# Closing stage of a hybrid decoder trunk: one token tile summed on TensorE, low parts before weightings, stores before the branch, zeros in the opening

## What was changed

Opening: DVE first writes zeros into `pt`, and PE multiplies them 12 times (`NIDLE`, float32, 128 columns, into a bank that is overwritten later) before it waits for anything else. The first projection starts at the first low part; only its fourth matmul waits for the second.

End: tile 0 is no longer weighted on DVE. Two diagonal matrices `cw_diag` with tile 0's weights are made on DVE early in turn `LAST`, PE adds the residual of tile 0 by the identity at the start of that turn (`add_tokens`), and after the down matmuls the two rows of tile 0 by the diagonal matrices (`add_weighted_rows`). Tile 0's first kept product moves from behind the up matmuls to ahead of them. The tile that is loaded and weighted early is now tile 1. The low parts `yel` of the last turn come ahead of the weightings of tiles 2 and 3 on DVE. On SP, ACT and DVE the final steps come ahead of the branch; results stand in `yt[t][:, 1, :]` instead of `[:, 0, :]`. The orders become `SUMMED` = 0, 2, 3, 1 and `NORMED` = 0, 2, 1, 3. The body of the branch is changed so that it does the final steps again.

```diff
+        NIDLE = 12
-        SUMMED, NORMED = (0, 3, 2, 1), (0, 3, 1, 2)
+        SUMMED, NORMED = (0, 2, 3, 1), (0, 2, 1, 3)
+        EARLY_ROWS, LATE_ROWS = (1,), (2, 3)
...
-            load_results(range(1))
+            load_results(EARLY_ROWS)
             for w in last_down:
                 wait_reuse(0, w)
                 load_unit_no(w, 0, found)
-            load_results(range(1, NT))
+            load_results((0,) + LATE_ROWS)
             sp_e.wait_ge(S["flag_ready"], 1)
             most = sp_e.value_load(flag[0:1, 0:1], min_val=0, max_val=T)
+            def store_results(base):
+                for n, t in enumerate(NORMED):
+                    sp_e.wait_ge(S["fin_last"], base + n + 1)
+                    sp_e.dma_start(out_v[t], yt[t][:, 1, :]).then_inc(S["out_done"], 16)
+            store_results(0)
             with sp_e.If(most > SLOT):
...
-            for n, t in enumerate(NORMED):
-                sp_e.wait_ge(S["fin_last"], n + 1)
-                sp_e.dma_start(out_v[t], yt[t][:, 0, :]).then_inc(S["out_done"], 16)
+                store_results(NT)
+                sp_e.wait_ge(S["out_done"], 2 * (16 * NT))
             sp_e.wait_ge(S["out_done"], 16 * NT)
...
+            st.mark(dve.memset(pt[:, 0:2, :], 0.0))
...
-                        gather_results(1, range(1))
+                        for j in range(2):
+                            dve.tensor_scalar(cw_diag[:, j, :], ident[:, :], cw[:, j, 0:1], None, ALU.mult).then_inc(S["comb"], 1)
+                        gather_results(1, EARLY_ROWS)
...
-                            if k and b == 0:
-                                gather_results(1, range(1, NT - 1))
...
-            gather_results(1, range(NT - 1, NT))
+            gather_results(1, LATE_ROWS)
+            dve.wait_ge(S["gfin_in"], 16)
...
+                stt(halves(yt[t][:, 1, :]), total, stat[:, 2, t:t + 1], halves(gfin[:, :]), ALU.mult, ALU.mult).then_inc(S["fin_last"], 1)
...
+            added(2)
+            first_scaled(0)
+            added(3)
+            first_scaled(2)
+            first_scaled(1)
+            first_scaled(3)
             with dve.If(most[0] > SLOT):
...
-            added(3)
-            scaled(0)
-            scaled(3)
-            added(2)
-            scaled(1)
-            scaled(2)
...
+            pe.wait_ge(S["dve_step"], 1)
+            for n in range(NIDLE):
+                nc.tensor.matmul(bank[3][:, 0:P], pt[:, 0, :], pt[:, 1, :], start=True, stop=True)
             pe.wait_ge(S["consts"], 1)
...
-                        pe.wait_ge(S["xt_ready"], max(c + 1, 2))
+                        pe.wait_ge(S["xt_ready"], c + 1)
                         if c == KC // 2:
                             pe.wait_ge(S["split_ready"], 1)
                         for j in range(BJ):
+                            if c == 0 and j == 1:
+                                pe.wait_ge(S["xt_ready"], 2)
...
+            def add_tokens():
+                pe.wait_ge(S["xe"], (LAST + 1) * 2)
+                for b in range(2):
+                    nc.tensor.matmul(TOTALS[0][:, b, :], ident[:, :], x2[:, 0, b * T:(b + 1) * T], start=True, stop=False, skip_group_check=True)
+            def add_weighted_rows():
+                pe.wait_ge(S["comb"], 2)
+                pe.wait_ge(y_in[0], 64)
+                for b in range(2):
+                    for j in range(2):
+                        nc.tensor.matmul(TOTALS[0][:, b, :], cw_diag[:, j, :], yt[0][:, j, b * T:(b + 1) * T], start=False, stop=False,
+                                         skip_group_check=True)
...
+                    if isinstance(c, int) and i == LAST:
+                        add_tokens()
                     for kind, dst, done in ((0, bank[2], S["g_done"]), (1, bank[3], S["gu_done"])):
-                        w = [loaded(h, kind).rearrange("p (c f) -> p c f", f=FE) for h in halves]
                         if kind and isinstance(c, int) and i == 0:
                             pe.wait_ge(S["lg_in"], 1)
+                        if kind and isinstance(c, int) and i == LAST:
+                            pe.wait_ge(S["pick_ready"], KEPT)
+                            pe.wait_ge(S["y_lo"], 2)
+                            kept_products(0, 0, False, False)
+                        w = [loaded(h, kind).rearrange("p (c f) -> p c f", f=FE) for h in halves]
...
-                    if isinstance(c, int) and i == LAST:
-                        pe.wait_ge(S["pick_ready"], KEPT)
-                        pe.wait_ge(S["y_lo"], 2)
-                        kept_products(0, 0, True, False)
...
             expert_pass(0)
-            add_sum(0, 0, False)
+            add_weighted_rows()
```

More of the change, by code:

```diff
@@ L282, in hybrid_trunk @@
         toks = sb(moe, "toks", [NPAIR + 1], I32)
+        cw_diag = sb(moe, "cw_diag", [2, P])
         moe.close()
@@ L407, in hybrid_trunk, with weighted_no @@
         ADDED = NT // 2
-        SUMMED, NORMED = (0, 3, 2, 1), (0, 3, 1, 2)
+        SUMMED, NORMED = (0, 2, 3, 1), (0, 2, 1, 3)
+        EARLY_ROWS, LATE_ROWS = (1,), (2, 3)
+        WEIGHTED = EARLY_ROWS + LATE_ROWS
+        def weighted_no(n, t):
+            return 2 * WEIGHTED.index(t) if n == 1 else 2 * len(WEIGHTED) + 2 * t
         def halves(row):
@@ L1038, in _, with final_norm @@
             expert_pass(0)
[L1039 to L1042, removed]
+            def final_norm(n, t, total, base):
+                act.activation(halves(yt[t][:, 1, :]), total, ACT.Square, accum_out=stat[:, 0, t:t + 1]).then_inc(S["sq_done"], 1)
+                act.wait_ge(S["sq_done"], base + n + 1)
+                act.activation(stat[:, 1, t:t + 1], stat[:, 0, t:t + 1], ACT.Sqrt, bias=eps[:, 0:1], scale=1.0 / D).then_inc(S["root"], 1)
             act.preload_act_table(ACT.Sqrt)
@@ L1047, in _ @@
                     act.wait_ge(S["c_ps"], SUMMED.index(t) + 1)
-                    total = TOTALS[t]
+                    final_norm(n, t, TOTALS[t], 3 * NT)
                 else:
[L1050 to L1054, removed]
+                    act.wait_ge(S["comb"], 2 + t - ADDED + 1)
+                    final_norm(n, t, halves(yt[t][:, 0, :]), 3 * NT)
+            with act.If(most[0] > SLOT):
+                act.preload_act_table(ACT.Silu)
+                with act.Fori(1, PASSES) as c:
+                    expert_pass(c)
+                act.wait_ge(S["c_ps"], 2 * NT)
+                act.preload_act_table(ACT.Sqrt)
+                for n, t in enumerate(NORMED):
+                    act.wait_ge(S["fin_last"], NT + n)
+                    final_norm(n, t, TOTALS[t], 4 * NT)
         @block.vector
@@ L1617, in _, with scaled, added, first_scaled @@
             expert_pass(0)
-            gather_results(1, range(NT - 1, NT))
+            gather_results(1, LATE_ROWS)
+            dve.wait_ge(S["gfin_in"], 16)
+            def scaled(t, total, root):
+                dve.wait_ge(S["root"], root)
+                st.link(dve.reciprocal(stat[:, 2, t:t + 1], stat[:, 1, t:t + 1]))
+                stt(halves(yt[t][:, 1, :]), total, stat[:, 2, t:t + 1], halves(gfin[:, :]), ALU.mult, ALU.mult).then_inc(S["fin_last"], 1)
+            def added(t):
+                dve.wait_ge(S["c_ps"], SUMMED.index(t) + 1)
+                for b in range(2):
+                    half = slice(b * T, (b + 1) * T)
+                    ins = dve.tensor_tensor(yt[t][:, 0, half], yt[t][:, 0, half], TOTALS[t][:, b, :], ALU.add)
+                ins.then_inc(S["comb"], 1)
+            def first_scaled(t):
+                scaled(t, TOTALS[t] if t < ADDED else halves(yt[t][:, 0, :]), NT + 2 + NORMED.index(t))
+            added(2)
[4 more added lines that the diff above has]
+            first_scaled(3)
             with dve.If(most[0] > SLOT):
-                dve.wait_ge(S["c_ps"], NT)
+                dve.wait_ge(S["comb"], 2 + NT - ADDED)
                 for t in range(NT):
[L1623 to L1629, removed]
+                    total = TOTALS[t] if t < ADDED else halves(yt[t][:, 0, :])
+                    dve.tensor_copy(halves(x2[:, t, :]), total).then_inc(S["rank_ready"], 1)
                 n = NT
@@ L1659, in _ @@
                 dve.wait_ge(S["c_ps"], 2 * NT)
[L1660 to L1678, removed]
-            added(3)
-            scaled(0)
-            scaled(3)
-            added(2)
-            scaled(1)
-            scaled(2)
+                for n, t in enumerate(NORMED):
+                    scaled(t, TOTALS[t], 2 * NT + 2 + n)
         @block.tensor
@@ L2053, in add_sum @@
             def add_sum(t, n, start):
-                pe.wait_ge(S["comb_in"], 2 * NT * n + 2 * t + 2)
+                pe.wait_ge(S["comb_in"], weighted_no(n + 1, t) + 2)
                 for b in range(2):
```

3 lines of the change are left out of this document (2 added, 1 removed).

## The program it belongs to

```python
xn = rms_norm(x, ffn_norm_g)
# each token picks one of 4 groups and in it two of 8 experts, with weights `combine`
for e in range(N_EXPERTS):                                   # 32 experts, width 256
    hid = jax.nn.silu(t @ w_expert_gate[e]) * (t @ w_expert_up[e])
    out = out + combine[:, e:e + 1] * (hid @ w_expert_down[e])
x = x + out.reshape(b, s, d)
return rms_norm(x, final_norm_g)
```

## Baseline

| | us |
|---|---|
| median of 3 runs | 727.65 |
| lowest and highest run | 726.57, 729.2 |
| the profiled execution's own time | 729.61 |
| its span in the trace | 727.7 |
| PE busy | 690.1 (95%) |
| DVE busy | 372.1 (51%) |
| ACT busy | 256.6 (35%) |

### One profiled run, no edit

The page is one execution under the profiler, slowest core; times in us unless marked ns, Lnnn a source line. Parts: engine busy times, 40 slices in busy tenths (PEclk is TensorE's granted clock), DMA queues, the critical chain, the costliest instruction groups (busy, mean ns, idle before and its releaser), DMA issues.

```text
span 727.7 us, 10026 instructions
## 1 busy us (share of the span) xinstructions
PE 690.1 (95%) x3935; PEld 511.0 (70%) x3935; DVE 372.1 (51%) x726; ACT 256.6 (35%) x426; POOL 80.0 (11%) x116
## 2 busy tenths in 40 slices
PE   5999999999999999999999999999999999998873
PEld 4888987877777777788888888665555555554542
DVE  5478996356676778755536214752413212112146
ACT  7332134466677776644224211220111111111113
POOL 2000922000000000100003000011111111121000
PEclk9999999999999999999999999999999999999997
DMA  7513144220222222295315598689999999999972
GB/s 234 174 60 116 59 125 145 72 73 2 73 73 73 73 73 73 89 381 166 109 36 218 220 375 341 274 327 381 403 418 420 402 419 419 418 420 418 419 301 118
DMA packets 60209, 163.52 MB, mean 225 GB/s; under 512 B 7846, under 2 KB 39667, under 8 KB 47868
## 3 DMA queue, kind: packets, MB, share of 16 engines
q1 hardware_dynamic: 54668, 150.71, 54.2%
q0 software_dynamic: 5488, 12.11, 4.4%
HBM read 154.64 MB, written 15.99 MB: 234 GB/s over the span
## 4 chain that ended last, share of the span: by engine, by line
PE 89%; DMA 4%; DVE 3%; ACT 2%; issue 1%; SPq 0%; POOLq 0%; DVEq 0%; ACTq 0%
PE psum L1696 30%; PE psum L2097 15%; PE psum L1792 12%; PE psum L2125 8%; PE psum L1971 6%; PE psum L1804 3%; DMA ring_z<-y_dram 3%; PE psum L2069 2%; PE psum L1817 1%; PE psum L1847 1%; DMA y_dram<-ye,slots 1%; DVE ring_x L1062 1%; PE psum L1930 1%; PE psum L1882 1%; PE psum L1870 1%
## 5 line engine op out<-in xcount | busy, mean ns | idle before, releaser
L1696 PE MATMUL psum<-xh,wh 128*128 128x512 f32 x256 | 99.9, 390 | 1.4 <-DVE xl L1062 1.4
L1696 PE MATMUL psum<-xl,wh 128*128 128x512 f32 x256 | 99.6, 389 | 0.0
L1696 PE MATMUL psum<-xh,wl 128*128 128x512 f32 x256 | 99.6, 389 | 0.0
L1065 DVE TENSOR_TENSOR wl<-raw,wh 128x1280 fp32r<-128x1280 f32 (+4 forms) x37 | 71.8, 1946 | 24.8 <-ACT wh L762 9.0
L1062 DVE SCALAR_TENSOR_TENSOR hid<-psum,rslot,act_g 128x256 f32<-128x256 f32 x17 | 8.2, 484 | 94.5 <-PE psum L2097 93.9
L1696 PEld LDWEIGHTS psum<-xh,wh 128*128 128x128 f32 x256 | 48.0, 188 | 11.6 <-DVE xl L1062 1.6
L1696 PEld LDWEIGHTS psum<-xh,wl 128*128 128x128 f32 x256 | 48.0, 188 | 10.1
L1696 PEld LDWEIGHTS psum<-xl,wh 128*128 128x128 f32 x256 | 48.1, 188 | 9.8
L1792 PE MATMUL psum<-xh,wh 128*128 128x512 f32 x128 | 52.2, 408 | 0.0
L1792 PE MATMUL psum<-xh,wl 128*128 128x512 f32 x128 | 50.1, 391 | 0.0
L1792 PE MATMUL psum<-xl,wh 128*128 128x512 f32 x128 | 49.9, 390 | 0.0
(11 more groups left out here) (376 smaller groups left out, 1446.1 us busy)
## 6 DMA issues: line engine op xcount, KB each, us to landing
raw<-in_w_gate SPq DMA_DIRECT2D x16, 1024.0 KB, 6.3
raw<-in_w_in SPq DMA_DIRECT2D x9, 1024.0 KB, 5.7
ring_w<-in_w_expert_up SPq DMA_DIRECT2D x9, 1024.0 KB, 18.8
ring_h<-in_w_expert_gate SPq DMA_DIRECT2D x8, 1024.0 KB, 20.1
ring_w<-in_w_expert_gate SPq DMA_DIRECT2D x6, 1024.0 KB, 20.7
ring_h<-in_w_expert_down SPq DMA_DIRECT2D x6, 1024.0 KB, 16.9
ring_e<-in_w_expert_down SPq DMA_DIRECT2D x6, 1024.0 KB, 18.5
ring_e<-in_w_expert_gate SPq DMA_DIRECT2D x6, 1024.0 KB, 15.7
```

What stands on the lines that cost most here:

```text
L1065: return dve.tensor_tensor(dst, src, hi.bitcast(F32), ALU.subtract)
L1696: last = nc.tensor.matmul(dst, a, b, start=start and n == 0, stop=stop and n == len(seq) - 1)
```

## Expected

PE, busy for 95% of the span, was taken as the bound. Opening -0.85, DVE's end -4.25 and SP's end +0.65 sum to -4.45, so 727.65 becomes 723.2 us; likeliest range 722.0 to 724.8, 8 in 10 within 721.6 to 725.4.

## Measured

The kernel now needs 0.61% less time.

The changed kernel took 724.1 us in the median of 11 runs (721.53 to 729.3), the kernel before 728.71 in 11 runs on the same chip (726.57 to 729.76). The ratio is 0.9939, with a 95% interval of 0.9922 to 0.9956: 4.4 us less (5.7 to 3.2). The profiled execution of the changed kernel took 724.1 itself, with a span of 722.2 against 727.7 before.

The account below looks back on a forecast made before the run.

Parts of the forecast that it names:

- The end on DVE: DVE's last stretch: -4.25 us, from 2.94 of jump, 2.64 of weighting, 0.5 of root waits, less 1.8 waiting for `yeh`.
- The roots: ACT's roots before DVE's final products: ready before they are wanted, for example tile 2 at 715.1, wanted at 716.1.
- Turn `LAST`: PE's last turn: `add_tokens` delays the gates by about 0.4 us; with the kept product's 0.93, just covered.
- The opening: Up to the first projection matmul: -0.85 us, 0.68 from starting one `xl` earlier and 0.17 from the zeros' early clock.
- The end on SP: After the last store's issue: SP's branch now follows the store and costs 0 to 0.65 us beyond its landing; 0.65 taken.
- 2.6 after issue: The last store on SP: a stored tile lands 2.6 us after its issue, so at 723.0.
- SP's jump costs more than DVE's: End on SP: jump at double, 5.74 us, so SP ends 2.87 later, gain 1.6, time 726.1; chance 0.10.
- The 3 us stay on DVE: End on DVE: idle stretch belongs to the place in the code, not the jump; gain 1.6, time 726.1; chance 0.06.
- SP jumps for nothing: End on SP: the jump costs nothing, as ACT's does; 722.55 us, inside the forecast, no separate chance given.
- Slower by the clock: PE from 699.5 us: idle time drops the clock to 1.2 GHz and it stays; time 736; chance 0.04.

Follow-up runs that it names:

- e3: The changed kernel with DVE's branch moved back ahead of the final sums and products; ratio 0.998 to the kernel before.
- e12: The same kernel as e5, profiled once more; one run, 730.15 us.
- e13: The same kernel as e6, profiled once more; one run, 725.97 us.
- e5: The changed kernel with tile 0 weighted on DVE again, without `add_tokens` and the diagonals, tile 1 weighted late; ratio 0.9997 to the kernel before.
- e2: The changed kernel without the zeros (no memset, no twelve matmuls); ratio 0.9943 to the kernel before.
- e1: The kernel before with only the opening of the change (zeros, start at the first low part); ratio 1.0004 to the kernel before.
- e4: The changed kernel with SP's branch put ahead of the four stores; ratio 0.9933 to the kernel before.
- e9: e4 without ACT's and DVE's branches and their bodies, PE's branch kept; ratio 0.9909 to the kernel before.
- e6: The changed kernel with the last turn's low parts behind the weightings of tiles 2 and 3 again; ratio 0.9999 to the kernel before.
- e11: e4 with the last tile's final product and store split into two halves of 512 columns; ratio 0.9947 to the kernel before.
- e7: The changed kernel with every branch and its block left out on all five engines; ratio 0.9933 to the kernel before.

## Looking back

### Why the prediction was right, and where it was off

The time, 724.1 by the median and 727.65 x 0.9939 = 723.2 by the ratio, lies in the predicted range, on the predicted side. That 4.4 us less by the ratio falls on the 4.45 of the sum is in part luck: the pieces that are the change's own came to 3.94, and executions differ by more than that. By its steps:

- **The end on DVE** was right in mechanism and size: -4.41 for -4.25. The idle stretch was the jump (e3: 2.90 for 2.94), the tile's weighting was worth its 2.64 (e12), and low parts first let PE start its products at once (e13: 3.64 without it). The predicted 10.65 from the first weighting to the end of the second low part came out as 10.64. The roots were early, as worked out.
- **Turn `LAST`** was right: the gates start 0.58 later against their weights than before (0.67 for 0.09), predicted 0.4, and `hid` covers it. What the working missed is the clock: with `add_tokens` taken away again it fell there in both executions (e5, e12), though why is not shown.
- **The opening** was right in its place, -0.94 for -0.85: the first low part came 0.28 sooner behind the fourth product (predicted 0.17), the rest is the start at it. In e2 all of it came without the zeros. That it reaches the end of the kernel is not shown: e1 can't tell 0.9 us.
- **The end on SP is the term that was mis-sized**: +0.65 predicted, +1.41 measured. The step that failed is the price of SP's jump, taken as 0 to 2.87, with DVE's jump as its upper bound: it took 3.60, 0.73 more, which is nearly all of the 0.76 that were missing. Why it takes longer is open; it did so in e3 too (3.54), where DVE's jump lay far from it. A second step failed without showing in the time: "DVE's and ACT's branches come earlier and hide behind the store". Their stalls do hide, their fetches hold up shares of the store, so "2.6 after issue" became 3.64. This landing is still 0.39 ahead of SP's jump, and it sets the end, by 0.84, only once SP's jump is out of the way (e4 to e9).
- **The rivals.** *SP's jump costs more than DVE's*: it did, by 0.73, not by 2.87. What was held against it, that stores leave the transfers mostly idle, was wrong: their share was 0.59 from 712 to 718 us. *The 3 us stay on DVE*: refuted by e3. *SP jumps for nothing*: refuted, 3.6. *Slower by the clock*: not in the changed kernel's profile, though the fall itself was there in e5, e12 and e6, in stretches of 3.41 to 6.82 us. In the profiles of e12 and e6 it cost 1.54 and 2.45 of the end, beside the 2.64 and 3.64 of what was taken back; by the ratios, 0.9997 and 0.9999, nothing of the gain was left in e5 and e6.

What stays open: 0.62 us between the first projection matmul and the first weighting. The same piece is 678.6 to 680.6 long in the four profiles whose clock stayed at 1.00 there (e1, e4, e11, e13), and 680.2 to 683.0 in the others, which all had a stretch at 0.50 near 145 or 495 us. The changed kernel's own runs go the same way: 721.53 to 724.1 us at a mean granted clock of 0.995 to 0.997, 725.13 at 0.994, 725.74 to 729.3 at 0.987 to 0.989. So 0.62 is less than executions differ by; no run tested the piece by itself. e4 is the best of the versions that do all the work, but its 0.9933 can't be told from 0.9939.

### What to carry to other kernels

An idle stretch that the profile calls "issue", behind a branch, can be the jump itself; take the branch away and put it back to see (here 2.87, gone, 2.83). Moved behind the engine's last work the stall no longer delays that work, but the fetch is a transfer, and the store that ran beside it here ended later. Cost a moved branch twice: its stall on its engine, at the price of the new place (here 3.5 to 3.6 and not 2.87), and its fetch on whatever transfer is last then. And when work is moved on or off a waiting PE, look at the granted clock behind that wait in more than one execution: here a fall of it cost 1.5 to 2.5 us of the end.

### What had not been expected of the hardware

- A store of 512 KB lands 2.6 us after its issue when no fetch of code runs beside it, even with stores 1.4 us apart (e7), and 3.0 to 4.1 when one does, though the fetches are 0.08 MB in all and the median share lands as before: one to three shares of sixteen are late, and the store is done with the last.
- The jumps beside stores took longer than those beside idle transfers: SP's 3.60, DVE's at its very end 3.54 (its branch over at 716.49, its next instruction at 720.03), against DVE's 2.87 before and 2.83 in e3. They also lead to another place in the code, and no run separates the two.
- The clock rose under transposes alone, at 12.70 in the kernel before and at 10.36 in e2, where they came 0.21 apart up to 10.31 and 0.11 from 10.45 on. The Trainium skill, "TensorE: Matmul & The Clock Gate", Part 4: PE-mode transpose, says that transposes do not engage the full clock; these two traces differ from it, and they decide here.
- The same kernel falls to half clock in one execution and not in the next (e6 and e13, at the same wait of 3.4 us), which moved the end by 29.98 - 27.53 = 2.45 us.
